# MLA weighing with values stationary and probabilities moving, gate and output projection in transposed layout

## The edit

In the weighing a 128-column stationary operand holds the 64 value columns of one head beside 64 columns of ones (zeros in the low part), and the probabilities move, 296 wide: six matmuls per unit instead of 18. The output is transposed, feature by query, in one PSUM bank instead of two halves of one; the sums stand in the other 64 rows. ScalarE takes it out per head, VectorE divides per pair of heads. The gate is computed transposed too, one block of 128 features after another, and kept as each ends; the queries get four PSUM banks instead of two. `final_stage` no longer transposes. The gate weights are laid out anew on the host.

```diff
@@ own_stage
-        gate_ps = [ps(f"gate{t}", [P, D]) for t in range(OWN_TILES)]
-        q_ps = [ps(f"q{i}", [P, CH]) for i in range(2)]
+        gate_ps = [ps(f"gate{i}", [P, CH]) for i in range(2)]
+        q_ps = [ps(f"q{i}", [P, CH]) for i in range(QUERY_BANKS)]
...
-            for k in range(KT):
-                query(3 * k)
-                pe.wait_ge(lo_done, at_of["gate", k])
-                for t, n in enumerate(OWN_ROWS):
-                    rows = slice(t * P, t * P + n)
-                    x_h, x_l, w_h, w_l = m.x_hi[:, k, rows], m.x_lo[:, k, rows], g_hi[:, k % 2], g_lo[:, k % 2]
-                    for i, (lhsT, rhs) in enumerate(((x_h, w_h), (x_h, w_l), (x_l, w_h))):
-                        for c in range(0, D, CH):
-                            last = nc.tensor.matmul(gate_ps[t][0:n, c:c + CH], lhsT, rhs[:, c:c + CH], start=(k == 0 and i == 0),
-                                                    stop=(k == KT - 1 and i == 2))
-                    if t < 2:
-                        query(3 * k + 1 + t)
+            for f in range(KT):
+                query(3 * f)
+                pe.wait_ge(lo_done, at_of["gate", f])
+                if f >= 2:
+                    pe.wait_ge(gate_kept, f - 1)
+                for k in range(KT):
+                    if k == KT // 2:
+                        query(3 * f + 1)
+                    cut = slice(k * P, (k + 1) * P)
+                    x_h, x_l, w_h, w_l = m.x_hi[:, k, 0:OWN], m.x_lo[:, k, 0:OWN], g_hi[:, f % 2, cut], g_lo[:, f % 2, cut]
+                    for i, (lhsT, rhs) in enumerate(((w_h, x_h), (w_h, x_l), (w_l, x_h))):
+                        last = nc.tensor.matmul(gate_ps[f % 2][:, 0:OWN], lhsT, rhs, start=(k == 0 and i == 0),
+                                                stop=(k == KT - 1 and i == 2))
                 last.then_inc(gate_done, 1)
+                query(3 * f + 2)
@@ mla_stage, TensorE
                         if H:
-                            pe.wait_ge(evacuated, H)
+                            pe.wait_ge(evacuated, 2 * H)
                     pe.wait_ge(exp_done, 2 * u + 1)
-                for t in range(OWN_TILES):
-                    hi = p_hi[:, u % 3, x, cut(t)]
-                    nc.tensor.matmul(out(t, HD + 1), hi, v_hi1, start=(first and t == 0), stop=False, skip_group_check=True)
-                    nc.tensor.matmul(out(t, HD), hi, v_lo, start=False, stop=False, skip_group_check=True)
-                if x == 0:
+                for part in range(2):
+                    nc.tensor.matmul(out_ps[:, 0:OWN], values(x, part), p_hi[:, u % 3, x], start=(n == 0 and x == 0 and part == 0), stop=False)
+                if x == 1:
                     pe.wait_ge(lo_done, u + 1)
-                for t in range(OWN_TILES):
-                    last = nc.tensor.matmul(out(t, HD + 1), p_lo[:, u % 3, x, cut(t)], v_hi1, start=False, stop=end, skip_group_check=True)
-                if x == 1:
+                    for y in range(2):
+                        last = nc.tensor.matmul(out_ps[:, 0:OWN], values(y, 0), p_lo[:, u % 3, y], start=False, stop=(n == UPH - 1 and y == 1))
                     last.then_inc(pv_done, 1)
@@ mla_stage, ScalarE (at the third unit of the next head, ahead of its exponentials)
+            def evacuate(H):
+                j = H // 2
+                act.wait_ge(pv_done, (H + 1) * UPH)
+                if j >= 2:
+                    act.wait_ge(gated, j - 1)
+                at = V_ROWS[H % 2]
+                nc.scalar.activation(sums[at, j % 2], out_ps[SUM_ROWS[H % 2], 0:OWN], ACT.Copy).then_inc(evacuated, 1)
+                nc.scalar.activation(weighed[at, j % 2], out_ps[at, 0:OWN], ACT.Copy, scale=m.scales[at, V_UNDO:V_UNDO + 1])\
+                  .then_inc(evacuated, 1)
@@ mla_stage, VectorE
-                for rows, ts in OWN_BLOCKS:
-                    nc.vector.reciprocal(recip[rows, H % 2, ts], out_ps[H % 2][rows, ts, HD]).then_inc(recips, 1)
...
+            def normalise(j):
+                dve.wait_ge(evacuated, 4 * (j + 1))
+                nc.vector.reciprocal(recip[:], sums[:, j % 2]).then_inc(recips, 1)
+                dve.wait_ge(recips, j + 1)
+                nc.vector.tensor_tensor(weighed[:, j % 2], weighed[:, j % 2], recip[:], ALU.mult).then_inc(normed, 1)
@@ final_stage
-                for k in range(KT):
-                    last = nc.tensor.transpose(mixT_ps[t % 2][:, k, 0:n], m.gate_own[0:n, t, k * P:(k + 1) * P], m.ident[0:n, 0:n])
-                last.then_inc(mixT_done, 1)
...
+                nc.scalar.activation(mix_hi[:, k], m.gate_own[:, k], ACT.Copy).then_inc(hi_done, 1)
                 nc.scalar.activation(w_hi[:, k], w_out_raw[:, k], ACT.Copy).then_inc(w_hi_done, 1)
...
+                nc.gpsimd.tensor_tensor(mix_lo[:, k], m.gate_own[:, k], mix_hi[:, k].bitcast(FP32), ALU.subtract).then_inc(lo_done, 1)
```

More of the change, by code:

```diff
@@ L1749, in own_stage @@
     PLAIN, ROTARY, SWAPPED = range(3)
+    QUERY_BANKS = 4
     ITEMS = [("lat", r) for r in range(2)]
@@ L1819, in query @@
                     pe.wait_ge(lo_done, at_of["head", j])
-                if e >= 2:
-                    was_j, was = QUERIES[e - 2]
+                if e >= QUERY_BANKS:
+                    was_j, was = QUERIES[e - QUERY_BANKS]
                     if was == PLAIN:
@@ L1830, in query @@
                     for i, (lhsT, rhs) in enumerate(((w_h, lat_hi[:, r]), (w_h, lat_lo[:, r]), (w_l, lat_hi[:, r]))):
-                        last = nc.tensor.matmul(q_ps[e % 2][:, 0:OWN], lhsT, rhs, start=(r == 0 and i == 0), stop=(r == 1 and i == 2))
+                        last = nc.tensor.matmul(q_ps[e % QUERY_BANKS][:, 0:OWN], lhsT, rhs, start=(r == 0 and i == 0), stop=(r == 1 and i == 2))
                 last.then_inc(query_done, 1)
-            for k in range(KT):
-                query(3 * k)
-                pe.wait_ge(lo_done, at_of["gate", k])
-                for t, n in enumerate(OWN_ROWS):
-                    rows = slice(t * P, t * P + n)
-                    x_h, x_l, w_h, w_l = m.x_hi[:, k, rows], m.x_lo[:, k, rows], g_hi[:, k % 2], g_lo[:, k % 2]
-                    for i, (lhsT, rhs) in enumerate(((x_h, w_h), (x_h, w_l), (x_l, w_h))):
-                        for c in range(0, D, CH):
-                            last = nc.tensor.matmul(gate_ps[t][0:n, c:c + CH], lhsT, rhs[:, c:c + CH], start=(k == 0 and i == 0),
-                                                    stop=(k == KT - 1 and i == 2))
-                    if t < 2:
-                        query(3 * k + 1 + t)
+            for f in range(KT):
[11 more added lines that the diff above has]
+                                                stop=(k == KT - 1 and i == 2))
                 last.then_inc(gate_done, 1)
+                query(3 * f + 2)
         @block.scalar
@@ L1865, in plain @@
                 for h, (rows, _, _) in enumerate(PLACES):
-                    nc.scalar.activation(m.q2[rows, 2 * j + h, 0], q_ps[3 * j % 2][rows, 0:OWN], ACT.Copy,
+                    nc.scalar.activation(m.q2[rows, 2 * j + h, 0], q_ps[3 * j % QUERY_BANKS][rows, 0:OWN], ACT.Copy,
                                          scale=m.scales[rows, Q_SCALE:Q_SCALE + 1]).then_inc(plain_hi, 1)
@@ L1885, in mask_row, with keep_gate @@
                 nc.scalar.activation(m.k2[0][extra:extra + 1, h, 0], key_mask[extra:extra + 1], ACT.Copy).then_inc(key_rows, 1)
+            def keep_gate(f):
+                act.wait_ge(gate_done, f + 1)
+                nc.scalar.activation(m.gate_own[:, f], gate_ps[f % 2][:, 0:OWN], ACT.Silu).then_inc(gate_kept, 1)
             for item in ITEMS[:2]:
@@ L1897, in _ @@
                 plain(k)
+                if k:
+                    keep_gate(k - 1)
                 if k >= 2:
@@ L1904, in _ @@
             rotary(KT - 2)
-            act.wait_ge(gate_done, KT)
-            for t, n in enumerate(OWN_ROWS):
-                nc.scalar.activation(m.gate_own[0:n, t], gate_ps[t][0:n], ACT.Silu).then_inc(gate_kept, 1)
+            keep_gate(KT - 1)
             rotary(KT - 1)
@@ L1967, in plain @@
                 for h, (rows, _, _) in enumerate(PLACES):
-                    nc.vector.scalar_tensor_tensor(m.q2[rows, 2 * j + h, 1], q_ps[3 * j % 2][rows, 0:OWN], m.scales[rows, Q_SCALE:Q_SCALE + 1],
+                    nc.vector.scalar_tensor_tensor(m.q2[rows, 2 * j + h, 1], q_ps[3 * j % QUERY_BANKS][rows, 0:OWN], m.scales[rows, Q_SCALE:Q_SCALE + 1],
                                                    m.q2[rows, 2 * j + h, 0], ALU.mult, ALU.subtract).then_inc(plain_lo, 1)
@@ L1976, in wave_of @@
                     dve.wait_ge(query_done, e + 1)
-                    nc.vector.scalar_tensor_tensor(into[:, j % 2], q_ps[e % 2][:, 0:OWN], m.scales[:, WAVE_SCALE:WAVE_SCALE + 1], wave[:, i],
+                    nc.vector.scalar_tensor_tensor(into[:, j % 2], q_ps[e % QUERY_BANKS][:, 0:OWN], m.scales[:, WAVE_SCALE:WAVE_SCALE + 1], wave[:, i],
```

(114 more changed lines are left out.)

## The program it belongs to

```python
def odd_layer(h, w_in, q_norm_g, w_qb, kv_norm_g, w_kvb, w_out):
    u = h @ w_in
    q_lat, kv_lat, k_rope, gate = jnp.split(
        u, [MLA_Q_RANK, MLA_Q_RANK + MLA_KV_RANK, MLA_Q_RANK + MLA_KV_RANK + MLA_ROPE], axis=-1)
    o = mla(q_lat, kv_lat, k_rope, q_norm_g, w_qb, kv_norm_g, w_kvb) * jax.nn.silu(gate)
    return o @ w_out
    # within mla, per head and block of queries:
        s = (jnp.einsum('bqhd,bkhd->bhqk', qn_b, k_nope)
             + jnp.einsum('bqhd,bkd->bhqk', qp_b, k_pe)).astype(jnp.float32)
        p = jax.nn.softmax(s, axis=-1).astype(v.dtype)
        return jnp.einsum('bhqk,bkhd->bqhd', p, v)
```

## The kernel as it stood

| what | value |
|---|---|
| median of 3 runs | 1946.41 us (1944.34 to 1950.02) |
| span of the profiled execution, slowest core (core 1) | 1948.0 us |
| spans of the 8 cores | 1917.9 to 1948.0 us |
| granted TensorE clock, median of die 0 and die 1 | 0.942, 0.955 |
| busy over the span: TensorE, VectorE, ScalarE, GpSimd | 91%, 59%, 51%, 17% |

### One profiled run, no edit

One profiled execution on the slowest core, in us unless ns is written; L12 is line 12 of the kernel. 1 busy time (PEld: TensorE's weight loads), 2 busy tenths in 40 slices (PEclk: granted clock), 3 DMA queues, 4 the chain that ended last, 5 costly groups with the idle time before them and its releaser, 6 DMA issues. The chain is left out here.

```text
span 1948.0 us, 33147 instructions; the slowest of 8 cores (1917.9 to 1948.0 us)
## 1 busy us (share of the span) xinstructions
PE 1770.7 (91%) x12738; PEld 1104.8 (57%) x12738; DVE 1156.6 (59%) x2615; ACT 998.3 (51%) x2122; POOL 321.7 (17%) x281
## 2 busy tenths in 40 slices
PE   6789979999999987999999799997685899999998
PEld 2433424444444454667777578885463566666665
DVE  3646526456553557887888555557767655555524
ACT  3654414554544455777777531116546555555542
POOL 0100000000000004121111000000054244444450
PEclk9888879999999997999999899997897999999997
DMA  9272474432324357477666264424341100000001
GB/s 292 100 189 75 85 77 126 115 128 87 123 87 121 84 117 146 101 159 161 118 136 121 75 196 130 130 86 125 106 120 43 45 1 2 2 2 1 2 2 61
DMA packets 206570, 188.83 MB, mean 97 GB/s; under 512 B 122323, under 2 KB 180859, under 8 KB 201739
## 3 DMA queue, kind: packets, MB, share of 16 engines
q1 hardware_dynamic: 196694, 177.31, 34.2%
q10 hardware_dynamic: 8983, 6.98, 2.4%
q0 software_dynamic: 736, 2.43, 0.4%
HBM read 141.40 MB, written 52.25 MB: 99 GB/s over the span
## 5 line engine op out<-in xcount | busy, mean ns | idle before, releaser
L904 DVE SCALAR_TENSOR_TENSOR pr_x_lo<-hT,mod_x_scale,pr_x_hi 128x512 f16<-128x512 f32 x224 | 169.8, 761 | 216.0 <-ACT pr_x_hi L861 215.4
L821 PE MATMUL pr_ps<-pr_x_hi,pr_w_hi 128*128 128x512 f16 x672 | 266.2, 396 | 32.7 <-DVE pr_result L899 25.5
L861 ACT ACTIVATE pr_x_hi<-hT,mod_x_scale 128x512 f16<-128x512 f32 x224 | 162.3, 733 | 218.0 <-PE pr_ps L821 217.8
L821 PE MATMUL pr_ps<-pr_x_lo,pr_w_hi 128*128 128x512 f16 x672 | 265.7, 395 | 0.0
L821 PE MATMUL pr_ps<-pr_x_hi,pr_w_lo 128*128 128x512 f16 x672 | 265.7, 395 | 0.0
L2256 POOL TENSOR_TENSOR ml_p_lo<-ml_p_f,ml_p_hi 128x592 f16<-128x592 f32 x128 | 167.2, 1307 | 216.0 <-ACT ml_p_f L2236 176.4
L1220 DVE CUSTOM_DVE_ANT_0 lc_biased<-lc_score,lc_table,score_scale 128x385 f32<-128x385 f32 (+3 forms) x248 | 146.0, 589 | 66.8 <-PE lc_score L1141 56.3
L2305 DVE TENSOR_REDUCE ml_peaks<-ml_aux 128x1 f32<-128x512 f32 (+1 forms) x192 | 128.1, 685 | 85.2 <-PE ml_aux L2144 83.2
L1141 PE MATMUL lc_score<-lc_k,lc_q 128*128 128x384 f16 (+1 forms) x768 | 165.1, 326 | 6.5 <-DVE lc_score L1251 6.3
L2233 ACT ACTIVATE ml_p_hi<-ml_scores 128x592 f16<-128x592 f32 x128 | 85.0, 664 | 157.2 <-PE ml_scores L2167 157.1
L1196 ACT ACTIVATE lc_probs<-lc_biased,lc_top 128x385 f32<-128x385 f32 (+3 forms) x256 | 150.9, 590 | 26.2 <-DVE lc_top L1220 22.4
(11 more groups left out here) (306 smaller groups left out, 3578.9 us busy)
## 6 DMA issues: line engine op xcount, KB each, us to landing
late_w<-in_ada_w SPq DMA_DIRECT2D x32, 512.0 KB, 3.8
pr_w_raw<-in_ev_w SPq DMA_DIRECT2D x6, 2048.0 KB, 10.6
st_x<-in_x SPq DMA_DIRECT2D x4, 2048.0 KB, 22.0
st_mod_w<-in_ada_w SPq DMA_DIRECT2D x4, 2048.0 KB, 17.9
lc_v<-na_v_dram SPq DMA_DIRECT2D x64, 128.0 KB, 4.0
o_raw<-mixT SPq DMA_DIRECT2D x16, 512.0 KB, 4.9
o_x<-in_x SPq DMA_DIRECT2D x16, 512.0 KB, 3.4
x<-o_x SPq DMA_DIRECT2D x16, 512.0 KB, 3.2
```

The lines of the kernel that those rows point to most:

```text
L821: last = nc.tensor.matmul(ps[e % BANKS][:, 0:width(n, f)], lhsT, rhs, start=(k == 0 and i == 0), stop=(k == KT - 1 and i == 2))
L861: nc.scalar.activation(hi, src, ACT.Copy, scale=scale).then_inc(hi_done, 1)
L904: nc.vector.scalar_tensor_tensor(lo, src, scale, hi, ALU.mult, ALU.subtract).then_inc(lo_done, 1)
```

## Forecast, written ahead of the run

TensorE was taken to bound the attention loop. From 1946 us, 72 us for the loop (at most 84, less some 12 of waits) and 8 us for both ends were subtracted, giving 1866 us, range 1845 to 1890 us.

## Measured

The edit saved 3.7% of the run time.

| | before | after |
|---|---|---|
| median | 1947.22 us (1944.34 to 1950.02, 4 runs) | 1875.82 us (1874.18 to 1885.77, 4 runs) |
| ratio, 95% interval | | 0.9633 (0.9605 to 0.9662) |
| span of the profiled execution, slowest core | 1948.0 us (core 1) | 1873.2 us (core 2) |
| instructions; busy TensorE, VectorE, ScalarE, GpSimd | 33,147; 91%, 59%, 51%, 17% | 30,125; 90%, 63%, 54%, 18% |

The kernel is 71 us faster; 1866 us had been predicted, with a range of 1845 to 1890 us. Ratios are of executions in which no die ran at a lower granted clock than usual; the experiment with later gathers has only one of them, and so no ratio.

A forecast was written before the change was run, and what follows sets the result against it.

The forecast's parts named there:

- TensorE bounds the loop, and a fall of its share shows: Attention loop: TensorE busy 49.52 of 50 us; its share of a unit falls from 2.88 to about 2.23 us.
- The weighing falls from 1.4 to 0.75 us a unit, at most 84 us: Attention loop's weighing: six 296-wide matmuls at 0.13 us replace about 1.4 us a unit; 128 units give at most 84 us.
- About 12 us come back as waits, mostly for VectorE's maxima: Attention loop: waits of roughly 0.7 us per head in its first half, plus a small one for the output bank.
- 0.7 us had been put on the first half: First half of each head, holding its twelve maxima: expected waits of roughly 0.7 us per head.
- The single output bank: Attention loop: a small wait expected for the one output bank, counted within the some 12 us of waits.
- So the loop gives 72 us: Attention loop: at most 84 us of TensorE time, less some 12 us of waits, gives about 72 us.
- 8 us at both ends: Before and behind the loop: fewer gate columns, activations off the stage's end, 24 transposes and their roundings gone; 8 us together.
- some 7 expected at full clock: Gate, before the loop: 56,832 streamed columns instead of 73,728, about 7 us less, partly hidden by other waits.
- The clock as the way to the other side: Attention loop granted 0.74: a unit takes 3.0 us, kernel about 1955 us; held unlikely, slower by over 0.3% given 0.02.

## Afterwards

### Why the prediction was right, and which term missed

The main cause of the 71 us, 67 of which lie in the attention loop: TensorE bounded the attention loop, and its weighing alternated between stationary operands of 128 and of 40 columns, four changes per tile of 128 keys at about 0.09 us each, some 92 us of a loop of 370 (starts 0.12 to 0.14 us apart across a change, 0.03 to 0.04 without one). The turned weighing has only 128-wide ones. Widening just the 40-column operands of the kernel before to 128 with zeros, all 18 narrow matmuls kept, cut the loop from 370.2 to 287.6 us and the kernel to 0.9573 of its time (0.9537 to 0.9608); the change itself reached 302.8 us and 0.9633 (0.9605 to 0.9662). So what helped was that the changes of width went, not that 18 matmuls per unit became six, nor that the values rather than the probabilities are stationary: nine narrow matmuls of one width need 0.27 us, the three wide ones that replace them 0.38.

The Trainium skill says in TensorEngine Tiling (Array Packing), section Key Properties, that a change of the tiling mode drains TensorE, and its section Available Configurations lists modes of 128, 64 and 32 columns. The trace agrees for the float16 operands of the loop, if a 40-column operand counts as such a mode: 0.120 us against 0.033 between two starts where the width changes. That the mode is what changes no record shows; the price is what was measured.

Width alone does not set that price, as other places in the trace before show. In two places with a narrow operand that the trace calls f32, the change was free. From the queries' 128-column operands to the 40-column ones of the gate there are 0.13 us, as between two query matmuls; and a transposition with 3 columns follows a score after 0.13 us, as a score does, and is followed by a 128-column weighing matmul after 0.11 us:

```profile
1432.43 0.30 PE L1831 MATMUL ow_q<-ow_lat_hi,ow_h_lo 128*128 128x296 f32 x1
1432.56 0.62 PE L1842 MATMUL ow_gate<-ow_g_hi,x_hi 128*40 128x512 f32 x2
...
1635.00 0.29 PE L2167 MATMUL ml_scores<-q,k 98*128 98x296 f16 x1
1635.13 0.28 PE L2149 MATMUL ml_aux<-ident_sb,top 128*3 128x128 f32 x1
1635.24 0.19 PE L2188 MATMUL ml_out<-ml_v,ml_p_hi 128*128 128x65 f16 x1
```

Nor is every f32 change free: in the first layer, from 128-column transpositions to matmuls with 64 stationary columns, there are 0.202 us (median), against 0.109 between two of the transpositions. The weight loads differ too. Between equal widths a load starts with the matmul ahead of its own, and so does the load of the free change to the gate; at a change in the weighing it starts only with its own matmul, 0.12 us behind the start of the one ahead (1622.49):

```profile
1432.43 0.25 PEld L1842 LDWEIGHTS ow_gate<-ow_g_hi,x_hi 128*40 128x40 f32 x2
...
1622.46 0.10 PEld L2189 LDWEIGHTS ml_out<-ml_v,ml_p_hi 128*128 128x128 f16 x1
...
1622.61 0.10 PEld L2188 LDWEIGHTS ml_out<-ml_v,ml_p_hi 128*40 128x40 f16 x1
```

What keeps that load back is not shown.

Point by point:

- *TensorE bounds the loop, and a fall of its share shows.* Right: busy 49.52 of 50 us before, and the loop fell by 67.4 us.
- *The weighing falls from 1.4 to 0.75 us a unit, at most 84 us.* Right in size: 0.76 us measured. But 1.4 us was read as one sum for 18 matmuls, without looking at the starts inside it. They would have shown that half of it was changes of width and that 64 or 65 columns cost 0.03 to 0.04 us, and so a far smaller edit with a larger gain in the loop (82.6 us against 67.4). The sum was also rounded up: twice 0.69 less 0.75 is 0.63 us a unit, 81 us for 128 units.
- *About 12 us come back as waits, mostly for VectorE's maxima.* Right in kind, and close in size: new waits took 11 us. With VectorE's forming of the keys' low part cut to 32 of 512 columns the loop fell by 14.3 us, to 288.5 us, and TensorE was busy for 50.00 of 50 us, so 14 us of waits were there to be taken away. The largest share was for the maxima, in the first half of a head, as forecast, but not all: of the 0.89 us per head that this edit took away, 0.50 lay in that half and 0.39 in the other. That the total came close is in part luck: 0.7 us had been put on the first half, though the working beside it (8.3 + 1.5 us of VectorE's work against 9.5 us of TensorE's) leaves only 0.3. The single output bank cost 0.3 us of waits from 1550 to 1800 us.
- *So the loop gives 72 us.* 67.4 measured. The weighing's start distances sum to 175 us before and 768 wide matmuls of 0.126 us to 97, so TensorE's own saving was 78 us where 84 had been taken, and the new waits left 67 of it.
- *8 us at both ends.* This is the term that missed: 2 us. The stage that makes queries and gate gave 5.1 us (70.5 to 65.4), of some 7 expected at full clock; its mean granted clock was 0.90 before and 0.84 after (cores 1 and 2). The last stage lost 3.0 us. Only what vanished was counted there, 24 transposes and their roundings, and not what took their place: behind the last weighing matmul stand two copies on ScalarE (0.41 and 0.50 us) and a reciprocal of 296 columns on VectorE (2.00 us, against 0.23 us for its two small ones before), and the mix's low part had moved to GpSimd, behind three gathers. TensorE stood idle for 10.7 us and began the output matmuls 11.1 us instead of 7.5 us behind the weighing. With the three gathers put behind GpSimd's third to fifth subtraction, that start came 3.4 us sooner, but the matmuls then waited 2.0 us for GpSimd further on, and of the stage 1 us was gained.
- *The clock as the way to the other side, by which the kernel would have taken 1955 us.* It did not come: the loop was granted 1.00 after, as before.

In the first stage the wait for the query banks went (11.9 us for VectorE's rotary products before, none after), but the wait for the split head weights grew from 10.0 to 19.6 us; how the 5.1 us divide between the four banks, the fewer gate columns and the activations taken from the end was not tried.

These are the waits of TensorE's matmuls in that stage (us in total, times, longest), before (1410 to 1490 us) and after (1407 to 1482 us):

```profile
PE ow_q L1831 <- DVE ow_straight L1977: 11.9, 7, 4.4
...
PE ow_q L1831 <- DVE ow_h_lo L1963: 10.0, 1, 10.0
```

```profile
PE ow_q L1832 <- DVE ow_h_lo L1970: 19.6, 6, 10.0
```

And the head of the last stage after, from the last weighing to the first output matmul:

```profile
1818.73 0.41 ACT L2252 ACTIVATE ml_sums<-ml_out 64x296 f32<-64x296 f32 x1 [1.90 <-PE ml_out L2203]
1819.17 0.50 ACT L2253 ACTIVATE ml_weighed<-ml_out,scales 64x296 f32<-64x296 f32 x1
1819.70 2.00 DVE L2336 RECIPROCAL ml_recip<-ml_sums 128x296 f32<-128x296 f32 x1 [17.32 <-ACT ml_weighed L2253]
...
1825.40 1.49 POOL L2535 DMA_INDIRECT o_x_own<-x,rows_at  x1 [0.30 <-issue]
...
1828.16 6.44 POOL L2392 TENSOR_TENSOR o_mix_lo<-gate_own,o_mix_hi 128x296 fp32r<-128x296 f32 x4
...
1829.46 1.19 PE L2407 MATMUL o_out<-o_w_hi,o_mix_hi 128*128 128x512 f32 x2 [10.76 <-POOL o_mix_lo L2392]
```

### What to carry to other kernels

Read the price of a matmul in a stream from the distances of the starts, one by one, not from the sum of a block: a ragged last tile among full ones can cost more by its change of width than all its columns do, as the float16 one did here, while the gate's f32 one in the same kernel cost nothing. Where the starts show such a price, try to pad the tile with zeros to the full width before the whole layout is turned (ordering the work so that equal widths stand together should help too, but was not tried). When an engine on the path gets faster, look for lumps in the work of the next one (here VectorE's maxima, in the first half of a head, where over half of the waits stood), since a mean load of 74% did not tell that it would hold things up; and at the end of a stage count what the new form puts behind the last matmul as well as what it takes away.

### What the runs showed of the hardware

- With float16 operands, a 128-column stationary operand behind a 40-column one, or the reverse, cost about 0.09 us more than a repeat of the same width at a granted clock of 1.00 (0.120 to 0.140 us against 0.028 to 0.042, with 64 or 65 moving columns). From f32 operands of 128 columns to f32 ones of 40 it cost nothing (0.134 us against 0.137, medians of the matmuls behind a query's last, 296 moving columns). The Trainium skill states about 60 cycles of overhead per matmul, TensorEngine Tiling (Array Packing), section Instruction Overhead; at 2.4 GHz that is an estimate of 0.025 us, and the shortest distances here, 0.028 us, agree.
- VectorE's reciprocal took 2.00 us for 128x296, against 0.47 us for a product of two tiles of that shape at the head of the last stage (0.66 us in the loop).
- After TensorE's 10.7 us of idle time ahead of the output matmuls, their first 4 us ran at a granted clock of 0.51, the lower level, in core 2 after the change. These are the stretches; a line has its length, the busy time (and count) of TensorE, its weight loads, VectorE, ScalarE and GpSimd, then the granted clock, the DMA share and GB/s:

```profile
1818.70:1829.40 10.70, 0.00 (x0) 0.00 (x0) 6.84 (x6) 6.89 (x12) 5.51 (x6) 0.70 0.42 138
1829.40:1833.40 4.00, 3.94 (x10) 3.16 (x11) 4.00 (x3) 4.00 (x7) 4.00 (x3) 0.51 0.21 69
1833.40:1850.00 16.60, 16.60 (x73) 13.28 (x72) 7.95 (x7) 3.15 (x5) 6.30 (x5) 1.00 0.00 0
```
